# A two-layer decoder trunk on one core: earlier norm weights, a first tile turned between memory keys and values, and half of the next layer's keys moved ahead of the routing

**Profile.** How to read it: one execution, slowest core, us unless ns; L and a number is a source line. 1 busy time by engine, 2 the same in 40 slices (tenths; PEclk the granted TensorE clock), 3 DMA queues, 4 the chain that set the end, 5 groups by cost and what they waited for, 6 DMA issues and landing times.

```text
span 1428.1 us, 17782 instructions
## 1 busy us (share of the span) xinstructions
PE 1305.2 (91%) x6316; PEld 1044.5 (73%) x6316; DVE 1002.4 (70%) x1446; ACT 802.7 (56%) x1147; POOL 93.2 (7%) x97
## 2 busy tenths in 40 slices
PE   3999998989889999999959999999993999999995
PEld 3797875768677888888748877567763788888882
DVE  4645468654579888888774546666455988888886
ACT  3344435445238888888663333444443688888872
POOL 1000000000011011110130000000001101111002
PEclk9999998899889999999989999989995999999998
DMA  8131013026149999999463101300523799999944
GB/s 292 61 117 60 1 60 117 1 74 265 59 182 352 408 415 413 417 409 405 143 191 118 59 1 59 118 1 1 209 110 143 264 402 412 414 411 414 416 167 182
DMA packets 52850, 297.97 MB, mean 209 GB/s; under 512 B 8848, under 2 KB 11952, under 8 KB 39216
## 3 DMA queue, kind: packets, MB, share of 16 engines
q1 hardware_dynamic: 32192, 243.28, 43.0%
q0 software_dynamic: 9232, 33.98, 6.5%
q10 hardware_dynamic: 11360, 19.86, 3.7%
HBM read 274.03 MB, written 23.07 MB: 208 GB/s over the span
## 4 chain that ended last, share of the span: by engine, by line
PE 80%; DVE 12%; issue 3%; ACT 3%; DMA 1%; ACTq 1%; POOL 0%; DVEq 0%; POOLq 0%
PE bank L1623 70%; DVE ring_r L1035 3%; PE bank L2018 2%; PE bank L1706 2%; PE bank L1720 2%; PE bank L1637 1%; DVE X L1035 1%; PE bank L2071 1%; DVE split_r L1035 1%; DVE st L1286 1%; DVE hT L1032 1%; DVE st L1035 1%; ACT xn L647 1%; DVE split_r L1065 1%; PE bank L1747 1%
## 5 line engine op out<-in xcount | busy, mean ns | idle before, releaser
L1623 PE MATMUL bank<-ring_r,split_r 128*128 128x512 f32 (+1 forms) x1984 | 588.9, 386 | 11.7 <-DVE split_r L1035 11.7
L1623 PE MATMUL bank<-split_r 128*128 128x512 f32 x1664 | 538.5, 398 | 13.5 <-DVE split_r L1035 11.1
L1035 DVE TENSOR_TENSOR ring_r<-ring,split_r 128x2048 fp32r<-128x2048 f32 x196 | 442.9, 2287 | 59.9 <-ACT split_r L932 55.4
L932 ACT ACTIVATE split_r<-ring 128x2048 fp32r<-128x2048 f32 x192 | 366.3, 1917 | 107.1 <-PE bank L1623 84.6
L1623 PEld LDWEIGHTS bank<-ring_r,split_r 128*128 128x128 f32 x1984 | 361.4, 191 | 80.8 <-DVE split_r L1035 13.4
L1623 PEld LDWEIGHTS bank<-split_r 128*128 128x128 f32 x1664 | 316.6, 190 | 80.2 <-DVE split_r L1035 12.5
L1035 DVE TENSOR_TENSOR ring_r<-ring,ring_r 128x2048 fp32r<-128x2048 f32 (+3 forms) x52 | 74.4, 1431 | 70.7 <-ACT ring_r L721 69.4
L1035 DVE TENSOR_TENSOR split_r<-bank,split_r 128x512 fp32r<-128x512 f32 x112 | 74.5, 687 | 36.8 <-ACT split_r L858 27.2
L595 POOL DMA_INDIRECT work<-xn_dram,lists x32 | 54.6, 1705 | 461.4 <-PE bank L2018 416.1
L820 ACT ACTIVATE hT<-bank,st 128x512 f32<-128x512 f32 (+3 forms) x64 | 33.7, 527 | 61.5 <-DVE st L1286 60.5
L1623 PE MATMUL bank<-ring 64*128 64x512 f32 (+3 forms) x128 | 54.3, 506 | 5.9 <-ACT hT L820 5.9
(11 more groups left out here) (234 smaller groups left out, 1369.9 us busy)
## 6 DMA issues: line engine op xcount, KB each, us to landing
ring<-in_w_gate SPq DMA_DIRECT2D x32, 2048.0 KB, 10.2
ring<-in_w_up SPq DMA_DIRECT2D x32, 2048.0 KB, 9.8
ring<-in_w_down SPq DMA_DIRECT2D x32, 2048.0 KB, 10.3
ring<-in_w_in SPq DMA_DIRECT2D x10, 2048.0 KB, 8.4
y_dram<-work ACTq DMA_DIRECT2D x30, 512.0 KB, 10.3
ring<-in_w_out SPq DMA_DIRECT2D x4, 2048.0 KB, 7.6
xn_dram<-xn POOLq DMA_DIRECT2D x2, 2048.0 KB, 8.9
X<-in_x SPq DMA_DIRECT2D x4, 512.0 KB, 7.6
```

Of the source, the lines that this page charges most:

```text
L932: nc.scalar.activation(hi, w, ACT.Copy).then_inc(e_hi.sem, 1)
L1035: return nc.vector.tensor_tensor(o, a, b, op)
L1623: return nc.tensor.matmul(o, w, v, start=first, stop=last)
```

**Starting point.**

| what | before |
|---|---|
| time, median of 3 runs | 1428.37 us (1426.63 to 1428.59) |
| the profiled execution, time / span | 1429.74 us / 1428.1 us |
| TensorE matmul busy | 1305.2 us (91%) |
| VectorE busy | 1002.4 us (70%) |
| ScalarE busy | 802.7 us (56%) |
| chain that ended last: TensorE / VectorE / ScalarE / DMA | 80% / 12% / 3% / 1% |

**Reference program.**

```python
for l in range(DEPTH):
    h = rmsnorm(x, norm_mix[l])
    proj = h @ w_in[l]                      # 1024 -> 2816
    ...                                     # three mixers: differential, stick-breaking, spatial gating
    x = x + mix @ w_out[l]
    x = x + memory_cross_attention(rmsnorm(x, norm_cross[l]), rmsnorm(mem, norm_mem[l]),
                                   w_cq[l], w_ck[l], w_cv[l], w_co[l])
    x = x + hierarchical_moe(rmsnorm(x, norm_ffn[l]), w_group[l], b_group[l], w_router[l],
                             b_router[l], w_gate[l], w_up[l], w_down[l])
return rmsnorm(x, norm_final)
```

**Change tried.** The loads of the positions and the four norm weights go from ScalarE's queue to SyncE's, ahead of x. In layer 0 the first tile of x is turned on TensorE between the memory keys and the memory values, and ScalarE and VectorE evacuate that tile before they split the first weight piece; ScalarE copies the keys before both. Each half of the first weight piece is waited for at its own first use. For layer 1, the keys are multiplied in two halves: the first behind the cross output's product of the last tile, the second behind the logits. VectorE's memory gain for layer 1 goes from behind the cross-attention loop into its second round. The keys of layer 1 and the ranks get other PSUM banks.

```diff
--- before.py
+++ after.py
@@ -89,6 +89,7 @@
 TURNED = ((0, 5), (4, 5), (1, 5), (5, 5), (2, 5), (6, 6), (3, 7), (7, 4))
 CROSS_BANK = ((0, 1), (2, 4), (5, 3), (6, 7))
 OVER = 3 * E
+KEY_BANK = ((2, 3), (1, 3))
 X_DONE = (4, 7, 10, 12)
 
 
@@ -447,6 +448,10 @@
                     p = memory_piece(l) + n
                     load(p, wide(p, 256), columns(w[l], 0, 256))
 
+            sp.dma_start(pos_i[:, :], positions[0].rearrange("(t p) -> p t", p=P),
+                         allow_slow_non_contiguous=True).then_inc(gains_loaded.sem, 16)
+            for n, g in enumerate((norm_mix, norm_cross, norm_ffn, norm_mem)):
+                sp.dma_start(gains[:, :, n, :], g.rearrange("l (p c) -> p l c", c=C)).then_inc(gains_loaded.sem, 16)
             for t in range(T):
                 sp.dma_start(X[:, t, :], x[0, t * P:(t + 1) * P, :]).then_inc(x_loaded.sem, 16)
             for l in range(DEPTH):
@@ -681,10 +686,6 @@
                 group_seed(l, k, n, width)
 
             act.dma_start(mraw[:, :, :], mem[0].rearrange("(t p) d -> p t d", p=P)).then_inc(mem_loaded.sem, 16)
-            act.dma_start(pos_i[:, :], positions[0].rearrange("(t p) -> p t", p=P),
-                          allow_slow_non_contiguous=True).then_inc(gains_loaded.sem, 16)
-            for n, g in enumerate((norm_mix, norm_cross, norm_ffn, norm_mem)):
-                act.dma_start(gains[:, :, n, :], g.rearrange("l (p c) -> p l c", c=C)).then_inc(gains_loaded.sem, 16)
             nc.scalar.preload_act_table_set("natural_log_exp_and_others")
             act.wait_ge(*mem_loaded(0, 1))
             for t in range(MT):
@@ -699,7 +700,7 @@
             def memory_keys(l):
                 for j in range(2):
                     act.wait_ge(*kv(l, j + 1))
-                    done(act, nc.scalar.activation(kmT[:, j, :], bank[2 + j][:, 0:M], ACT.Copy), k_out)
+                    done(act, nc.scalar.activation(kmT[:, j, :], bank[KEY_BANK[l][j]][:, 0:M], ACT.Copy), k_out)
 
             def split_high(l, q):
                 p, half, n = split_piece(l, q)
@@ -723,9 +724,10 @@
             act.wait_ge(*gains_loaded(0, 5))
             for l in range(DEPTH):
                 if l == 0:
+                    memory_keys(0)
+                    norm_high_tile(0, 0)
                     split_high(0, 0)
                     split_high(0, 1)
-                    memory_keys(0)
                 else:
                     nc.scalar.preload_act_table_set("natural_log_exp_and_others")
                     act.wait_ge(*xn_stored(l - 1, 1))
@@ -738,7 +740,7 @@
                         if t < T:
                             act.wait_ge(*mix_rstd(0, T * (l - 1) + t + 1))
                             nc.scalar.activation(xn[:, t, :], X[:, t, :], ACT.Copy, scale=stat(SEED + t)).then_inc(norm_xn["mix"].sem, 1)
-                for t in range(T) if l == 0 else ():
+                for t in range(1, T) if l == 0 else ():
                     norm_high_tile(l, t)
                 squares = sq_c.rearrange("p (t n) -> p t n", t=T)
                 split_high(l, 2)
@@ -1164,17 +1166,19 @@
             memory_gain(0, mhT)
             for t in range(T):
                 norm_tile(0, "mix", t)
+            dve.wait_ge(*mh_stored(0, 1))
+            norm_low_tile(0, 0)
             split_low(0, 0)
+            memory_values(0, (0,))
             split_low(0, 1)
-            memory_values(0)
+            memory_values(0, (1,))
             dve.wait_ge(*consts_made(0, 17))
             step(nc.vector.tensor_copy(neg_tri_r[:, :], neg_tri))
             step(nc.vector.tensor_copy(neg_one_r[:, :], neg_one))
 
             for l in range(DEPTH):
                 if l == 0:
-                    dve.wait_ge(*mh_stored(0, 1))
-                    for t in range(T):
+                    for t in range(1, T):
                         norm_low_tile(0, t)
                     rotary_angles()
 
@@ -1375,14 +1379,12 @@
                     t = i - 3
                     if 0 <= t < T:
                         norm_tile(l, "ffn", t)
+                    if i == 1 and l + 1 < DEPTH:
+                        dve.wait_ge(*mh_loaded(l, 1))
+                        memory_gain(l + 1, mg)
                     t = i - 4
                     if 0 <= t < T:
                         norm_evac_tile(l, "ffn", 2, t, (2, 6)[t % 2])
-
-                if l + 1 < DEPTH:
-                    dve.wait_ge(*mh_loaded(l, 1))
-                    memory_gain(l + 1, mg)
-
 
                 lg = cut(rt, R_LOG, T, G + E)
                 eg, e2 = cut(rt, R_EG, T, G), cut(rt, R_E2, T)
@@ -1435,7 +1437,7 @@
                         step(nc.vector.tensor_copy(prod, wide_))
                 done(dve, tt(mask_b[:, :, :], prod, wide_, ALU.add), masks)
                 dve.wait_ge(*ranks(l, 1))
-                rank = bank[1][:, 0:T * E].rearrange("p (t e) -> p t e", t=T)
+                rank = bank[7][:, 0:T * E].rearrange("p (t e) -> p t e", t=T)
                 e16 = iotaE[:, None, :].broadcast_to([P, T, E])
                 es = stat(224, T)
                 buf = cut(rt, 384, T, E)
@@ -1450,7 +1452,7 @@
                     done(dve, tt(ids_b[:, n, 1, :, :], o, tile_base[:, :, :]), hot_ready if n else dve_step)
                 dve.wait_ge(*lists_mm(l, 1))
                 done(dve, nc.vector.tensor_copy(lists[:, :], bank[0][:, 256:256 + E]), lists_ready)
-                step(nc.vector.reduce_max(stat(228), bank[1][:, T * E:T * E + E], AX.X))
+                step(nc.vector.reduce_max(stat(228), bank[7][:, T * E:T * E + E], AX.X))
                 done(dve, scale_(over[:, :], stat(228), float(P), None, ALU.is_gt), over_ready)
                 if l + 1 < DEPTH:
                     memory_values(l + 1, (0,))
@@ -1650,13 +1652,13 @@
                     ins = mm(o, a[1], b[0], False, half == 1 and c == 3)
                 return ins
 
-            def memory_keys(l):
+            def memory_keys(l, columns=(0, 1)):
                 pe.wait_ge(*mg_ready(l, 1))
                 w = wide(memory_piece(l), 256)
                 use(memory_piece(l) + (1 if l else 0))
-                for j in range(2):
+                for j in columns:
                     for c in range(C):
-                        ins = mm(bank[2 + j][:, 0:M], w[:, c, j * P:(j + 1) * P], mg[:, c, :], c == 0, c == C - 1)
+                        ins = mm(bank[KEY_BANK[l][j]][:, 0:M], w[:, c, j * P:(j + 1) * P], mg[:, c, :], c == 0, c == C - 1)
                     ins.then_inc(kv.sem, 1)
 
             def memory_values(l, tiles=range(MT)):
@@ -1677,14 +1679,15 @@
 
             pe.wait_ge(*mh_done(0, 4))
             memory_keys(0)
+            norm_tile(0, "mix", 0, (0, 1))
             memory_values(0)
             pe.wait_ge(*k_out(0, 2))
-            pe.wait_ge(*v_out(0, 2))
 
             for l in range(DEPTH):
                 f, b = first_piece(l), expert_piece(l)
 
-                norm_tile(l, "mix", 0, (0, 1))
+                if l:
+                    norm_tile(l, "mix", 0, (0, 1))
                 norm_tile(l, "mix", 1, (2, 3))
 
                 def b_place(kb):
@@ -1747,15 +1750,17 @@
                         ins = nc.tensor.transpose(bank[b][:, t * P:(t + 1) * P], xn[:, t, cc * P:(cc + 1) * P], ident[:, :])
                     ins.then_inc(a_tr.sem, 1)
 
-                for half in range(2):
-                    pe.wait_ge(*w_lo(l, half))
                 for t in range(T):
                     pe.wait_ge(*norm_dve["mix"](l, t + 1))
                     for half in range(2):
+                        if t == 0:
+                            pe.wait_ge(*w_lo(l, half))
                         ins = split_product(bank[W_BANK[t]][:, :], slice(t * P, (t + 1) * P), half, 512, first=l)
                         if half:
                             ins.then_inc(proj.sem, 1)
                         elif t < 2:
+                            if l == 0:
+                                pe.wait_ge(*v_out(0, 2))
                             norm_tile(l, "mix", t + 2, (2 * t + 4, 2 * t + 5))
                         elif t == T - 1:
                             ins.then_inc(half_used.sem, 1)
@@ -1953,6 +1958,8 @@
                             for c in range(2):
                                 ins = mm(bank[4 + n][:, :], ocT[:, c, t * P:(t + 1) * P], wco[:, c, 512 * n:512 * n + 512], c == 0, c == 1)
                             ins.then_inc(co_mm.sem, 1)
+                        if t == T - 1 and l + 1 < DEPTH:
+                            memory_keys(l + 1, (0,))
                     t = i - 1
                     if 0 <= t < T:
                         pe.wait_ge(*c_pt_act(l, t + 1))
@@ -1990,13 +1997,13 @@
 
 
                 if l + 1 < DEPTH:
-                    memory_keys(l + 1)
+                    memory_keys(l + 1, (1,))
                 pe.wait_ge(*masks(l, 1))
                 for t in range(T):
                     for t2 in range(t + 1):
```

(4 more changed lines are left out.)

**Forecast.** TensorE, with 80% of the chain of waits, was taken to set the end. From 1428.4 us, 6 us for the start and 3.5 us for the middle gave 1418.9, predicted as 1419 us, range 1414.5 to 1424.5.

**Outcome.** New time over old: 0.9969, so close to no change.

| what | before | after |
|---|---|---|
| time, median of 20 runs each, run side by side | 1428.66 us (1425.79 to 1434.48) | 1426.34 us (1422.55 to 1430.34) |
| ratio of the times | 1 | 0.9969, 95% interval 0.9959 to 0.9979 |
| the profiled execution, time / span | 1429.74 / 1428.1 us | 1430.34 / 1428.7 us |
| chain that ended last: TensorE / VectorE / ScalarE / DMA | 80% / 12% / 3% / 1% | 77% / 11% / 4% / 2% |

The change saves 0.31% (about 4.4 us, between 3.0 and 5.9), where 9.5 us were forecast. The two medians lie only 2.3 us apart; this text goes by the ratio of all runs and its interval. The profiled execution of after took 1430.34 us, the longest of its 20, so its span cannot be set against that of before; its stages can.

What follows compares the result with a forecast made beforehand.

Steps and rivals of the forecast that it cites:

- What then comes last is ScalarE, which is issuing loads until 32.94: Start: ScalarE, after issuing loads, then VectorE set the first product of x at about 40.3 us, 6 us less.
- The work behind the issue: Start, after ScalarE's loads: key copies 0.8 us, tile 0 2.2, first half piece 1.9, then VectorE 2.3.
- Early norm weights, keys about 4 us sooner: Start: VectorE's 4.03 us idle for norm weights before the memory gain goes, so keys start about 4 us sooner.
- Half of the keys fills TensorE's wait, and the logits run faster: Middle: half the keys fills TensorE's 3.50 us idle time; 32 logit products take about 3.7 us instead of 6.85.
- Net 3.5 us: Middle: saving from earlier logits and masks, less about 1 us for TensorE's waits or slow values and 0.3 us for memory gain.
- The strongest way to a slower end: Start: small packets hold SyncE's queue, x lands some 10 us later; with middle's gain lost, 1432 us; slower given 0.05.

**Why the prediction was partly right.**

The direction was right. The forecast saving of 9.5 us was more than twice the measured 4.4 us, and the time, 1426.3 us, lies above the forecast 1414.5 to 1424.5. The main cause: ScalarE cannot take its part in the new start before it has issued 14 loads, and this issue ended later after the change, at 36 to 39 us instead of 32.8. With these loads taken from ScalarE and given to GpSimd, the changed kernel starts its first product of x at 37.92 us instead of 46.69 and takes 1417.4 us, 12.9 us less than before, while the same move alone in the kernel before changes nothing (ratio 1.0000, 0.9984 to 1.0016).

- Step that failed: "What then comes last is ScalarE, which is issuing loads until 32.94", and with it the forecast that the first product of x would start at 40.3 us and the start save 6 us. The engine was the right one; its time was taken from the trace of before as if the change could not move it. The end of its issue moved by 3.5 to 6.4 us in two traces of the changed kernel, and the first product came at 43.7 and 46.7 us. With only the start changed (the early weights, the first tile, the order of the splits) the time was 1.0003 of before (0.9986 to 1.0021), so the 6 us were not there. Tile 0, which was to be evacuated while the values are multiplied, was evacuated in the first of these traces from 40.18 us on, when TensorE had been done with them for 3.8 us.
- What moved it. x comes behind the weights of the norms on SyncE's queue, so the issue starts at 19.4 to 19.7 us instead of 18.7. And the third piece of the input weights is sent earlier, because the keys are done earlier, and falls into the issue, which stretches from 14.1 to between 16.9 and 19.6 us. With that piece held back until the memory values were multiplied the stretch was 14.6 us again and the first product came at 41.45 us, close to the forecast. That is one trace, and the piece need not be the whole: at about the time it was sent, when ScalarE began on the router's weights, ScalarE was already 1.9 to 3.4 us behind the kernel before. From about 24 us on its loads take mostly longer to issue, 0.7 to 7.2 us each against about 0.5, in the kernel before too, and after the later start four or five of them are left for that stretch instead of three. How the delay divides between the two was not measured.
- The work behind the issue: sized right. From the end of the issue to the first product it took 7.4 us in both traces. The forecast's own four terms (key copies, tile 0, first half piece, VectorE) make 7.2, so its sum should read 40.1 and not 40.3; this changes nothing.
- Early norm weights, keys about 4 us sooner: right, and more. The keys start 5.5 us earlier: the wait of 4.03 us is gone, and ScalarE begins on the memory at 7.29 us instead of 8.80, with no small loads to issue first.
- Half of the keys fills TensorE's wait, and the logits run faster: right in kind. The 3.50 us wait became 0.32; the 32 logit products took 3.87 to 4.63 us in the five traces with this part of the change, not 3.7. The masks came 3.0 us earlier relative to cross-attention, and the moved memory gain cost it nothing to speak of (cross-attention from its first turning to the last cross product 30.16 us against 30.10).
- "Net 3.5 us" for the middle: the stage gave 3.7 to 4.9 us up to the first expert product, but about 2.6 us to the end of layer 0's experts, and 2.4 us (0.1 to 4.7) when only the routing was changed. The step left out was TensorE's clock behind the stage. In every trace with the earlier routing the second expert's first 24 products took 6.93 to 7.20 us at a granted clock of 0.76 to 0.79, and in every trace without it 5.58 to 5.59 us at 1.00. TensorE also waits for the second expert's rows now, 0.33 to 2.93 us, but a wait of 1.32 us stood there too in the kernel before with those 14 loads on GpSimd, and the rows are still turned 3.5 to 4.9 us sooner than before, counted from cross-attention's last output product. Why the low level falls on these products was not tested.
- The strongest way to a slower end, x and the weights 10 us late behind the small loads: ScalarE began on x 1 us later (12.71 us instead of 11.73), and no more.

What stays open is how much of the start's 0 to 3 us reaches the end in the mean run: two traces of the changed kernel differ by 3 us in the first product, and timed alone that part cannot be told from nothing.

The Trainium skill's page "DMA: Bandwidth & Descriptors" says, in its section "Issuing engines are not separate DMA queues", that DMAs started by different engines run on the same 16 DMA engines and interleave. The stretched issue here is in line with that: one load of 256 KB took ScalarE 4.04, 1.54 and 1.44 us to issue in three traces where SyncE's third piece was on its way, and 0.68 to 1.29 us in the three where it was sent later. The same section calls the time that a sequencer spends on issuing "usually small relative to the DMA itself". Here it is not: the router's 64 KB took ScalarE 5.61 us to issue, of 13.9 us until they landed, and all 14 loads took 19.56 us, all of it on the path; the measurement decides.

**What to carry to other kernels.**

When work is moved earlier behind an engine that is busy with DMA issues, that engine's end is not a constant: earlier work frees buffers, the freed buffers start loads, and those loads can lengthen the issue. Keep loads that nobody needs soon off the queue of an engine that is about to be on the path; here, with the change in place, moving 14 loads to an idle GpSimd queue was worth another 8.7 us, twice what the whole change brought, and without the change nothing. And follow a gain further than the stage in which it was made: here the second expert's rows were turned 3.5 to 4.9 us sooner, and about half of that was lost in the next 18 us, in products that ran at the high clock level before and partly at the low one now.

**What the runs showed of the hardware.**

GpSimd issued the 14 loads in 9.2 us (18.20 to 27.41 us, with the change), while the issue by ScalarE took 14.1 to 19.6 us. The loads of ScalarE stall from about 24 us on in all six traces in which it issues them, when one issue grows from 0.45 to 2.39 us in the first trace of the changed kernel and to 1.8 to 2.1 us in the others; GpSimd's issues stay at 0.5 to 1.1 us.

At TensorE's low clock level (1.2 GHz) a product of 512 columns costs 0.2 us more than at the high one (2.4 GHz): in the kernel before the first expert's products start 0.43 us apart from 417.15 to 420.57 us, at a granted clock of 0.50, and the second expert's 0.23 us apart from 433.76 to 437.08, at 1.00.

The granted clock can drop while TensorE works without a pause, and not at the same place in two runs of one kernel. Windows of the first and then of the second trace of the changed kernel (busy us and instructions of the five engines, granted clock, DMA share, GB/s):

```profile
90.00:120.00 30.00, 30.00 (x139) 23.70 (x138) 17.78 (x25) 12.92 (x19) 0.00 (x0) 0.94 0.32 109
```

Second trace:

```profile
90.00:120.00 30.00, 30.00 (x146) 23.80 (x145) 19.42 (x32) 11.38 (x16) 0.00 (x0) 1.00 0.31 111
```

TensorE is busy for all of the 30 us from 90 to 120 us in both, at 0.94 in one (0.66 in the last 5 us, 1.00 until then) and 1.00 in the other. From the first product of x to the last cross product the first trace takes 332.5 us and the second 327.0 us, with the same instructions. This is the size of the whole change, and it is why one trace's span cannot judge it.
